# A state-space stage joined with the projection that follows it, and attention scores from rounded parts

**Profiler page.** The page is one execution under the profiler, slowest core; times in us unless marked ns, Lnnn a source line. Parts: engine busy times, 40 slices in busy tenths (PEclk is TensorE's granted clock), DMA queues, the critical chain, the costliest instruction groups (busy, mean ns, idle before and its releaser), DMA issues. The chain is left out here.

```text
span 2255.0 us, 23160 instructions
## 1 busy us (share of the span) xinstructions
PE 2113.6 (94%) x9419; PEld 1534.2 (68%) x9419; DVE 1060.8 (47%) x1721; ACT 639.4 (28%) x1047; POOL 246.5 (11%) x131
## 2 busy tenths in 40 slices
PE   5886999999999999999999999999998989989997
PEld 1453547588777777777777887777666655559875
DVE  5685879953032322322322216899732323451345
ACT  4523212122223233333333321012223533240232
POOL 0110002112211111111111211000002100000000
PEclk9998999999999999999999999999999999999999
DMA  7311022301301111111112215221101120020100
GB/s 261 126 56 56 19 70 80 103 19 47 112 29 39 38 39 39 38 39 38 38 29 94 66 29 179 82 76 51 22 26 40 28 107 1 1 117 34 56 38 37
DMA packets 127121, 135.23 MB, mean 60 GB/s; under 512 B 14603, under 2 KB 106194, under 8 KB 125977
## 3 DMA queue, kind: packets, MB, share of 16 engines
q1 hardware_dynamic: 121723, 111.58, 15.5%
q0 software_dynamic: 5152, 22.15, 2.6%
q10 hardware_dynamic: 142, 0.03, 0.0%
HBM read 116.77 MB, written 15.80 MB: 59 GB/s over the span
## 5 line engine op out<-in xcount | busy, mean ns | idle before, releaser
L172 PE MATMUL banks<-h_hi,fr_w_rest 128*128 128x512 f32 x1152 | 465.7, 404 | 10.5 <-DVE h_rest L907 5.4
L173 PE MATMUL banks<-h_rest,fr_w_hi 128*128 128x512 f32 x1152 | 450.4, 391 | 0.0
L174 PE MATMUL banks<-h_hi,fr_w_hi 128*128 128x512 f32 x1152 | 449.9, 391 | 0.0
L172 PEld LDWEIGHTS banks<-h_hi,fr_w_rest 128*128 128x128 f32 x1152 | 216.7, 188 | 85.8 <-issue 35.4
L174 PEld LDWEIGHTS banks<-h_hi,fr_w_hi 128*128 128x128 f32 x1152 | 216.7, 188 | 47.3
L173 PEld LDWEIGHTS banks<-h_rest,fr_w_hi 128*128 128x128 f32 x1152 | 217.1, 188 | 41.9 <-issue 1.0
L1497 DVE COPY arena<-banks 128x768 f32<-128x768 f32 (+1 forms) x64 | 52.8, 825 | 371.9 <-PE banks L1258 371.9
L1178 POOL TENSOR_TENSOR fr_w_rest<-arena,fr_w_hi 128x1024 fp32r<-128x1024 f32 x45 | 107.5, 2389 | 529.9 <-ACT fr_w_hi L1341 529.9
L490 PE MATMUL banks<-arena 128*128 128x512 f32 x256 | 120.3, 624 | 35.7 <-issue 31.5
L1364 ACT ACTIVATE arena<-banks,arena 128x512 f32<-128x512 f32 x92 | 63.2, 687 | 259.8 <-PE banks L174 259.7
L766 DVE SCALAR_TENSOR_TENSOR arena<-arena 128x1024 f32<-128x1024 f32 (+5 forms) x108 | 129.0, 1195 | 3.7
(11 more groups left out here) (348 smaller groups left out, 3421.4 us busy)
## 6 DMA issues: line engine op xcount, KB each, us to landing
arena<-in_w_in SPq DMA_DIRECT2D x80, 512.0 KB, 3.8
arena<-in_w_ada POOLq DMA_DIRECT2D x6, 2048.0 KB, 18.8
arena<-in_x SPq DMA_DIRECT2D x4, 1024.0 KB, 18.9
arena<-in_fwd SPq DMA_DIRECT2D x16, 256.0 KB, 5.0
filter_spectra<-arena POOLq DMA_DIRECT2D x2, 2048.0 KB, 6.6
arena<-in_inv SPq DMA_DIRECT2D x16, 256.0 KB, 2.6
arena<-filter_spectra SPq DMA_DIRECT2D x2, 2048.0 KB, 8.4
arena<-in_w_out SPq DMA_DIRECT2D x8, 512.0 KB, 8.3
```

Of the source, the lines that this page charges most:

```text
L172: nc.tensor.matmul(out, ll, rh, start=start, stop=False)
L173: nc.tensor.matmul(out, lh, rl, start=False, stop=False)
L174: return nc.tensor.matmul(out, lh, rh, start=False, stop=stop)
```

**Starting point.**

- median of 3 runs: 2261.66 us (2257.03 to 2278.43)
- profiled execution, its own time: 2257.28 us
- its span: 2255.0 us
- TensorE busy: 2113.6 us, 94% of the span
- weight loads busy (they overlap TensorE): 1534.2 us, 68%
- VectorE busy: 1060.8 us, 47%
- ScalarE busy: 639.4 us, 28%
- GpSimd busy: 246.5 us, 11%

**Reference program.**

```python
z = x @ w_in[i]                                     # x: (1024, 1024)
xs, gs, cq, ckv, kr, gm = jnp.split(z, IN_SPLIT_POINTS, axis=-1)
ys = s5_branch(xs, ...) * jax.nn.silu(gs)           # state space, 32 groups of 16
ym = mla_branch(cq, ckv, kr, cos, sin, ...) * jax.nn.silu(gm)
mix = jnp.concatenate([ys, ym], axis=-1) @ w_out[i]

def s5_branch(...):                                 # its end
    y = y.reshape(bsz, seqlen, SSM_WIDTH) + d_skip * uf
    y = jax.nn.gelu(y)
    return y * jax.nn.sigmoid(y @ w_glu + b_glu)

def mla_branch(...):                                # 4 heads, 128 + 64 wide
    q = (rms_norm(cq, q_norm_g) @ w_uq).reshape(bsz, seqlen, MLA_HEADS, QK_DIM)
    q = jnp.concatenate([q[..., :QK_NOPE], rotary(q[..., QK_NOPE:], cos, sin)], axis=-1)
    kv = (rms_norm(ckv, kv_norm_g) @ w_ukv).reshape(bsz, seqlen, MLA_HEADS, QK_NOPE + V_HEAD)
    k_nope, v = kv[..., :QK_NOPE], kv[..., QK_NOPE:]
    k = jnp.concatenate([k_nope, jnp.broadcast_to(rotary(kr, cos, sin), ...)], axis=-1)
    s = jnp.einsum('bqhd,bkhd->bhqk', qb, k) * scale          # causal
    return jnp.einsum('bhqk,bkhd->bqhd', softmax(s), v)
```

**Patch.** The stage `project_second` loses its own block: it now returns pieces of engine programs, which `output_and_states` calls at the ends (and in the middle) of its own. All eight latent tiles come ahead of the state outputs. The outputs of two banks are computed together, with products on the lower and the upper 64 rows in alternation. ScalarE rounds x2's columns between the latent tiles, VectorE forms their remainders between the second and the third output bank, and two halves of the projection precede the transposes of the gelu. The first weight tile is loaded ahead, and the up weights of the attention are loaded during the projection. In `latent_attention` values come first, and queries and keys are made a head ahead, six jobs a head: those of head 0 before the units, the others within the units of the head before. They are stored as rounded part and remainder, and a score tile is five products of such parts, at least 256 columns wide. Arena places change accordingly. The core of the diff:

```diff
         block = ctx.enter_context(nc.Block())
 
         @block.gpsimd
         def _(pool):
             pool.wait_ge(w_tr, 8)
             nc.gpsimd.memset(K.at(S5M, 4096), 0.0).then_inc(m_clear, 1)
+            second.remainders(pool)
...
             sp.wait_ge(m_clear, 1)
             for t in range(TC):
                 sp.dma_start(M[16 * t:16 * t + 16, :, :, 16 * t:P], Ksb[0:16, :, :, 0:P - 16 * t]).then_inc(toeplitz, 16)
+            second.loads(sp)
...
-            def outputs(n):
-                q, g2 = n // 2, n % 2
+            def outputs(q):
+
                 pe.wait_ge(h_ready, q + 1)
-                if n < 6:
+                if q < 3:
                     pe.wait_ge(v_read, 2 + q)
                 else:
-                    pe.wait_ge(y_ready, n - 5)
-                half = slice(64 * g2, 64 * g2 + 64)
+                    pe.wait_ge(y_ready, 2)
+                out = lambda g2, i: PS[:, y_bank[2 * q + g2], i * P:(i + 1) * P]
                 for i in range(4):
                     j = 4 * q + i
-                    out = PS[:, y_bank[n], i * P:(i + 1) * P]
-                    nc.tensor.matmul(out, U[:, g2, j, :], M[:, g2, j, :], start=True, stop=False)
-                    nc.tensor.matmul(out, G[0][half, j, :], QR[half, j, 1:9, :], start=False, stop=False)
-                    last = nc.tensor.matmul(out, G[1][half, j, :], QN[half, j, 1:9, :], start=False, stop=True)
-                last.then_inc(y_mm, 1)
+                    for g2 in range(2):
+                        nc.tensor.matmul(out(g2, i), U[:, g2, j, :], M[:, g2, j, :], start=True, stop=False)
+                    for state, taps in ((G[0], QR), (G[1], QN)):
+                        for g2 in range(2):
+                            half = slice(64 * g2, 64 * g2 + 64)
+                            last = nc.tensor.matmul(out(g2, i), state[half, j, :], taps[half, j, 1:9, :], start=False, stop=(taps is QN))
+                            if i == 3 and taps is QN:
+                                last.then_inc(y_mm, 1)
 
             pe.wait_ge(lat_in, 16)
             pe.wait_ge(v_read, 1)
-            for i in range(3):
+            for i in range(NT):
                 latents(i)
             pe.wait_ge(toeplitz, 16 * TC)
-            for n in range(8):
-                outputs(n)
-                if n < 5:
-                    latents(3 + n)
+            for q in range(4):
+                outputs(q)
+            second.products(pe)
...
+                if i == 0:
+                    act.wait_ge(v_mm, 8)
+                if i < 4:
+                    second.round_columns(i)
+                if i == 4:
+                    second.round_columns(7)
+            for k in range(4, 7):
+                second.round_columns(k)
+            act.wait_ge(h_ready, 4)
+            second.round_weights(act, 0)
             for q in range(4):
                 act.wait_ge(y_ready, 2 * q + 2)
                 nc.scalar.activation(yg[:, :, q * P:(q + 1) * P].rearrange("p t (g c) -> p g t c", c=16), xs[:, 8 * q:8 * q + 8, :, :],
                                      ACT.Gelu_apprx_tanh).then_inc(gelu_done, 1)
+            second.evictions(act)
...
             for n in range(8):
                 q, g2 = n // 2, n % 2
+                if n == 2:
+                    dve.wait_ge(lat_mm, NT)
+                    for k in range(KT):
+                        second.rest_of_columns(dve, k)
...
+    def loads(sp):
+        def tile(T):
+            sp.dma_start(w_raw[w_at(T)].rearrange("p (k n) -> p k n", n=P), w[:, :, col_of(T):col_of(T) + P]).then_inc(w_in[T % 2], 16)
+
+        tile(0)
+        sp.dma_start(posr[0:NT, :].bitcast(i32), io["positions_2"].rearrange("o (i p) -> (o i) p", p=P)).then_inc(small_in, 16)
+        sp.dma_start(invf, bcast_rows(io["inv_freq"])).then_inc(small_in, 16)
+        sp.wait_ge(gelu_done, 4)
+        tile(1)
+        sp.dma_start(wglu, io["w_glu_2"][0].rearrange("(k p) n -> p k n", p=P)).then_inc(glu_in, 16)
+        tile(2)
+        for T in range(3, 8):
+            sp.wait_ge(proj_mm, 2 * (T - 1))
+            tile(T)
+            if T == 4:
+                wukv = io["w_ukv_2"][0].rearrange("p (h two n) -> p two h n", h=4, two=2)
+                sp.dma_start(K.at(W_UQ, 2, 768), io["w_uq_2"][0].rearrange("(k p) n -> p k n", p=P)).then_inc(K.up_in, 16)
+                sp.dma_start(K.at(W_UK, 4, P), wukv[:, 0, :, :]).then_inc(K.up_in, 16)
+                sp.dma_start(K.at(W_UV, 4, P), wukv[:, 1, :, :]).then_inc(K.up_in, 16)
+
...
+    def remainders(pool):
+        for T in range(8):
+            pool.wait_ge(w_hi, T + 1)
+            hi, lo = w_split[w_at(T)]
+            nc.gpsimd.tensor_tensor(lo, w_raw[w_at(T)], hi.bitcast(fp32), ALU.subtract).then_inc(w_rest, 1)
...
+    def products(pe):
+        def project(n):
+            T, h = n // 2, n % 2
+            pe.wait_ge(w_rest, T + 1)
+            if n >= 2:
+                pe.wait_ge(proj_ready, n - 1)
             for k in range(KT):
...
+        pe.wait_ge(y_ready, 4)
+        project(0)
+        project(1)
+        pe.wait_ge(gelu_done, 4)
+        pe.wait_ge(lat_ready, NT)
+        for n in range(8):
+            c, h = n // 2, n % 2
+            if n >= 6:
+                pe.wait_ge(y_taken, n - 5)
+            for i in range(4):
+                last = nc.tensor.transpose(PS[:, y_tr_bank[n], i * P:(i + 1) * P], yg[:, 4 * h + i, c * P:(c + 1) * P], ident)
+            last.then_inc(y_tr, 1)
+        project(2)
+        pe.wait_ge(pos_ready, 1)
+        pe.wait_ge(y_taken, 8)
+        nc.tensor.transpose(PS[:, 7, 0:NT], posf[0:NT, :], ident[0:NT, 0:NT]).then_inc(pos_tr, 1)
+        for n in range(3, 8):
+            project(n)
...
+    def round_columns(k):
+        nc.scalar.copy(x_parts[k][0], x2T[:, k, :]).then_inc(x_hi, 1)
+
+    def round_weights(act, T):
+        act.wait_ge(w_in[T % 2], 16 * (T // 2 + 1))
+        nc.scalar.copy(w_split[w_at(T)][0], w_raw[w_at(T)]).then_inc(w_hi, 1)
...
+        round_weights(act, 1)
...
+        take_projection(0)
+        take_projection(1)
+        for n in range(8):
+            c, h = n // 2, n % 2
+            act.wait_ge(y_tr, n + 1)
+            dst = ygT[:, c, :].rearrange("p (n t) -> p t n", t=TC)[:, 4 * h:4 * h + 4, :]
+            nc.scalar.copy(dst, PS[:, y_tr_bank[n], :].rearrange("p (a b) -> p a b", b=P)).then_inc(y_taken, 1)
+        for n in range(2, 8):
+            take_projection(n)
...
+    def rest_of_columns(dve, k):
+        hi, lo = x_parts[k]
+        dve.wait_ge(x_hi, rounded.index(k) + 1)
+        nc.vector.tensor_tensor(lo, x2T[:, k, :], hi.bitcast(fp32), ALU.subtract).then_inc(x_rest, 1)
...
+        for h in range(2):
+            dve.wait_ge(l_taken, 7 + h)
+            rows = kr_parts[64:128, h * 512:(h + 1) * 512]
+            link(nc.vector.tensor_tensor(rows, PS[64:128, 2 + h, :], rows.bitcast(fp32), ALU.subtract))
...
+        if step < len(units) and units[step][0] + 1 < MLA_HEADS and units[step][1] < UPS:
+            h, i = units[step]
+            up_job[h + 1, i] = len(t_jobs)
+            t_jobs += [("x", h + 1, i, 0)]
...
+            for i in range(NT):
+                if i >= 4:
+                    pe.wait_ge(v_ready, i - 3)
+                nc.tensor.matmul(PS[:, i % 4, :], ckvT[:, i * P:(i + 1) * P], wuv, start=True, stop=True).then_inc(v_mm, 1)
...
+                if i == 0:
+                    pe.wait_ge(t_taken, up_job[h, UPS - 1] + 1)
...
-                half = slice(64 * (h % 2), 64 * (h % 2) + 64)
+                rows = slice(i * P, (i + 1) * P)
+                (nh, nl), (kh, kl), (rh, rl) = qn[h % 2], kn[h % 2], qr[h % 2]
                 n = (i + 1) * P
                 for c in range(0, n, 512):
-                    e = min(n, c + 512)
+                    e = max(min(n, c + 512), c + 256)
                     out = PS[:, 2 * (u % 2) + c // 512, 0:e - c]
-                    nc.tensor.matmul(out, qnT[:, h, i * P:(i + 1) * P], knT[:, h, c:e], start=True, stop=False)
-                    last = nc.tensor.matmul(out, qrT[half, h // 2, i * P:(i + 1) * P], krT[half, c:e], start=False, stop=True)
+                    nc.tensor.matmul(out, nl[:, rows], kh[:, c:e], start=True, stop=False)
+                    nc.tensor.matmul(out, nh[:, rows], kl[:, c:e], start=False, stop=False)
+                    nc.tensor.matmul(out, rl[:, rows], kr_parts[:, c:e], start=False, stop=False)
+                    nc.tensor.matmul(out, rh[:, rows], kr_parts[:, c:e], start=False, stop=False)
+                    last = nc.tensor.matmul(out, nh[:, rows], kh[:, c:e], start=False, stop=True)
                 last.then_inc(s_done, 1)
+
+            def project_up(g):
+                _, h, n, _ = t_jobs[g]
+                if g >= 2:
+                    pe.wait_ge(t_taken, g - 1)
+                out, cols = PS[:, 4 + g % 2, :], slice(n % 2 * 512, n % 2 * 512 + 512)
+                if n < 2:
+                    for c in range(2):
```

(191 more changed lines are left out.)

258 lines of the change are left out of this document (51 added, 207 removed).

**Predicted.** TensorE was taken to set the time, waiting mainly at stage borders. Savings of 14 + 11 + 8 + 9 - 2 = 40 us take the profiled 2257 us to 2217, between 2198 and 2238.

**Effect.** The kernel now needs 2.7% less time.

The changed kernel takes 2200.24 us (median of 4 runs, 2198.78 to 2206.91), against 2259.78 us for the kernel before in its runs beside it: a ratio of 0.9725, 95% interval 0.9669 to 0.9781. The time lies at the lower edge of the predicted range, 17 us under its likeliest value.

A forecast was written before the change was run, and what follows sets the result against it.

The forecast's parts named there:

- the price of the attention's loop: In the attention's loop: rounded score products save 20 us, 18 up jobs add about 20, new waits cost 2.
- Row halves: In the state outputs: two of three products per triple overlap as paired 64-row halves, 33 us to 22, saving 11 us.
- The wait between outputs and projection: Between state outputs and projection: 17 us of waiting, of which the joined stage removes 14 us.
- The border to the attention: Ahead of the attention: early up weights save 8 us; the first exponential comes some 9 us sooner beside the DMA.
- The units: In the attention: scores save about 5 us a head, 18 up jobs add about 20 us, new waits cost 2.
- 2 us of new waits: In the attention's loop: moving the 18 up jobs in adds waits that cost 2 us.
- the feared chain: In the up jobs: 18 exposed chains cost 45 us; without row-half overlap, 2270 us; slower 0.02.

**Why the prediction went the right way and 17 us too short.**

**The step that failed is the price of the attention's loop.** The forecast had the 32 units 2 us slower, and they came 8.9 us faster. It priced the two old score products by the rate of f32 products in a long row of equals and put the change between products of 128 and of 64 rows at nothing, without a reason; that change is 14.8 us. Second comes a wait that was sized 5 us too small, at the border between outputs and projection.

**The main cause of the gain is the joined stage, 31.5 of 57.4 us.** With the earlier attention put back behind it, the kernel still ran at 2224.22 us, 24 us above the changed kernel's 2200.24, and its first exponential came 31.2 us sooner than in the kernel before. Two things make up the 31.5 us: the state outputs in alternating row halves, and a border at which TensorE no longer waits.

**Row halves: forecast 11 us, measured 13.** The prediction said that products over the lower and the upper 64 rows overlap when they alternate. They do: four of them take 0.64 us, as long as two on one half, and two triples 1.28 us where one took 1.06. With the products put back bank by bank, and nothing else changed, the outputs took 33.7 us instead of 20.5 and the kernel 2212.85 us. That all latents now come first has no part in this. But 3.2 of the 13 us are not overlap: the new order also halves the changes between 128 and 64 rows, and a product of 128 rows that stands between those of 64 takes 0.42 us where two in a row take 0.64. The forecast left this out, and it is the term that it left out of the scores too. The Trainium skill, "TensorEngine Tiling (Array Packing)", Key Properties, says that different tiles can execute weight loads and matmuls in parallel; the 0.64 us for four agree.

**The wait between outputs and projection: forecast 14 us, measured 19.** The mechanism held and the size was off. The forecast added latents, outputs, two projection halves and transposes to 99 us, took the other 17 us up to the second half's eviction as waiting, and expected to remove 14 of them. Its 50 us for the latents were too many: 128 records at 18.31/48 us are 48.8, and the eight tiles in one run took 48.2. With that, and 3.4 us instead of 4.5 for the transposes, some 20 us of waiting and low clock were there to be removed. From the end of the outputs to the last half's eviction the kernel before needed 138.1 us (1680.8 to 1818.9), the changed one 118.9 us. Waits of 3.0 us at the barrier, 3.8 us for ScalarE's copies and 6.5 us for the column remainders went, and with them a lower clock: 0.73 in the transposes and 0.52 in the first projection products, 1.00 throughout after. Of the prediction's two reasons, columns rounded under the latents and a projection that runs while gelu does, the second is the smaller. With the gelu and its transposes ahead of the projection again, the kernel took 2204.18 us: 2.85 us of waiting, and transposes that took 6.35 us instead of 3.41 at a clock of 0.55. The other 13 us went with the rest of the stage's changes: columns rounded between the latent tiles, no barrier, and the transpose of the positions put behind a projection half, where ScalarE's copies hold up nothing. How they share the 13 us is open.

**The border to the attention: forecast 8 + 9 us, measured 17.0, by two errors that cancel.** That the sum is right is luck. The prediction booked nearly the whole 8.5 us wait for the up weights as gain. But the barrier and the start of the stage lay under that wait: after, the first product waits 3.8 us with the weights long there, and 4.7 us are gained (the first product moved from 1831.0 to 1794.8 us, 36.2 us, of which 31.5 came from ahead). From there to the first exponential it is 31.0 us instead of 43.3, 12.2 us rather than 9; no run separates the parts of that.

**The units: forecast 2 us slower, measured 8.9 us faster. This is the largest miss.** The prediction priced the scores by the rate of f32 products in a long row of equals, 1.74 us for a pair of 512 columns, and got 20 us of saving for five rounded products in place of two f32 ones. Put back as two f32 products, one over 128 and one over 64 rows, in the otherwise changed kernel, the scores cost 31.4 us more in the units and the kernel ran at 2234.14 us. With the second product over 128 rows as well, in one run, the units lost 14.8 us of that. So 16.6 us is what the rate alone gives, where 20 were forecast, and the missing term is the change between 128 and 64 rows: 48 pairs of products, about 0.31 us a pair, in rows 0.95 and 1.05 us where 0.86 us would be paid. The five rounded products all use 128 rows, and pay it nowhere. The Trainium skill, "TensorEngine Tiling (Array Packing)", Key Properties, states that changing the tiling mode drains TensorE; the rows agree, with 0.1 to 0.2 us at each change.

The queries and keys moved into the units, 18 jobs, were priced at 20 us and 2 us of new waits. With these jobs left out, and the queries and keys of the first head used for all four, the units took 26.2 us less, 1.46 us a job. A second pair of runs agrees: the earlier attention's units behind the joined stage took 134.6 us, and the new units with the old scores, which hold the jobs, 160.3 us, 25.7 us more. So the feared chain (product, copy, remainder: 2.5 us or more each) stayed mostly covered, and 31.4 - 26.2 = 5.2 us are gained. Of the other 3.7 us of the 8.9, 3.2 are the clock: in the profile of before it was 0.53 in the units' first 6 us, while the same attention behind the joined stage ran there at 1.00 and took 134.6 us rather than 137.8. No forecast term stood for that.

Together: 13.3 (latents and outputs) + 19.2 (from there to the last projection half) - 1.0 (the latents began 1.0 us later) + 17.0 (to the first exponential) + 8.9 (the units) = 57.4 us, where 40 were forecast.

**What to carry to other kernels.**

Price a product by rows that stand in its own surroundings: an f32 product next to one with another number of rows cost 0.1 to 0.2 us more here than in a row of equals, and two products on opposite row halves, in alternation, about as much as one. So group products with the same number of rows. At a stage border, look for what can be rounded or copied under the products ahead of it, and for what waits out of order, before moving products across it; here all of that and the joined block brought 13 us, and the moved halves 4 to 6. When a load is taken off a border, look for what its wait had covered: of 8.5 us only 4.7 came back.

**What the runs showed of the hardware.**

- Two f32 products over opposite 64-row halves overlap: four took 0.64 us in alternation, and bank by bank two on the same half took the same 0.64 us.
- Going from products of 128 rows to 64 and back cost about 0.31 us for each pair of f32 score products, 14.8 us over 48 pairs, and no more for wide pairs than for narrow ones. Among products of 128 columns, one of 128 rows took 0.42 us between products of 64 rows, and two in a row there took 0.64 us.
- After a wait of 2.85 us, with TensorE busy at a granted clock of 1.00 ahead of it, the next stretch of 7.5 us, which holds the end of that wait, was granted 0.55, so mostly the lower of the two levels, 1.2 GHz instead of 2.4. The transposes in it took 6.35 us against 3.41, as much again as the wait itself.
- The clock was not the same in each execution at the same place: after a wait of 1.43 us ahead of the first scores of the same attention, the first 6 us of the units were granted 0.53 in one execution and 1.00 in another, which is some 3 us. What decided it was not tried.
